# Seven block products of sums in fourteen pairs of three products

**Profiler page.** How to read it: one execution, slowest core, us unless ns; L and a number is a source line. 1 busy time by engine, 2 the same in 40 slices (tenths; PEclk the granted TensorE clock), 3 DMA queues, 4 the chain that set the end, 5 groups by cost and what they waited for, 6 DMA issues and landing times.

```text
span 1218.7 us, 18391 instructions
## 1 busy us (share of the span) xinstructions
PE 1209.5 (99%) x7391; PEld 1048.8 (86%) x7391; DVE 583.0 (48%) x1019; ACT 666.7 (55%) x899; POOL 896.8 (74%) x389
## 2 busy tenths in 40 slices
PE   9999999999999999999999999999999999999998
PEld 8987888888888888899999888888889878888887
DVE  6847546330356688546662254331053673334025
ACT  6873757655457665446544464444356666444433
POOL 7977468659868810868589788889867548998974
PEclk9999999999999999999999999999999999999999
DMA  9755355537746666646466766666648445676652
GB/s 302 210 162 173 105 154 161 150 103 220 210 123 180 199 209 201 199 129 183 130 175 217 255 192 190 191 189 198 199 127 281 136 120 170 191 203 185 208 166 70
DMA packets 147771, 218.32 MB, mean 179 GB/s; under 512 B 9392, under 2 KB 79591, under 8 KB 147687
## 3 DMA queue, kind: packets, MB, share of 16 engines
q1 hardware_dynamic: 144295, 209.92, 57.1%
q10 hardware_dynamic: 3392, 7.23, 1.7%
HBM read 216.08 MB, written 1.05 MB: 178 GB/s over the span
## 4 chain that ended last, share of the span: by engine, by line
PE 97%; DVE 1%; ACT 1%; DMA 0%; issue 0%; SPq 0%; DVEq 0%; ACTq 0%
PE acc L2237 17%; PE acc L2274 10%; PE acc L2275 10%; PE acc L2276 10%; PE acc L2244 9%; PE pm L2290 5%; PE acc L2281 4%; PE acc L2283 4%; PE acc L2284 4%; PE acc L2203 2%; PE acc L2204 2%; PE acc L2205 2%; PE acc L2709 1%; PE acc L2708 1%; PE acc L2452 1%; PE acc L2710 1%
## 5 line engine op out<-in xcount | busy, mean ns | idle before, releaser
L633 POOL TENSOR_TENSOR wlo<-raw,whi 128x1024 fp32r<-128x1024 f32 (+4 forms) x382 | 891.6, 2367 | 309.4 <-ACT whi L647 253.8
L647 ACT ACTIVATE whi<-raw 128x1024 fp32r<-128x1024 f32 (+4 forms) x404 | 405.9, 1029 | 249.4 <-PE acc L2276 96.7
L2237 PE MATMUL acc<-XT,whi 128*128 128x512 f32 x960 | 230.1, 391 | 2.9 <-DVE f1r L1675 2.7
L2237 PEld LDWEIGHTS acc<-XT,whi 128*128 128x128 f32 x960 | 176.2, 188 | 38.1 <-DVE f1r L1675 3.1
L2244 PEld LDWEIGHTS acc<-XT,wlo 128*128 128x128 f32 x960 | 123.3, 191 | 4.8
L2244 PE MATMUL acc<-XT,wlo 128*128 128x256 f32 x960 | 124.8, 283 | 0.0
L2274 PE MATMUL acc<-whi,XT 128*128 128x512 f32 (+4 forms) x296 | 112.6, 380 | 0.1
L2281 PE MATMUL acc<-XT,whi 128*128 128x256 f32 x392 | 111.9, 285 | 0.0
L2283 PE MATMUL acc<-XT,whi 128*128 128x256 f32 x392 | 110.9, 283 | 0.0
L2284 PE MATMUL acc<-XT,wlo 128*128 128x256 f32 x392 | 110.9, 283 | 0.0
L2275 PE MATMUL acc<-wlo,XT 128*128 128x512 f32 (+4 forms) x296 | 110.0, 372 | 0.0
(11 more groups left out here) (493 smaller groups left out, 2140.1 us busy)
## 6 DMA issues: line engine op xcount, KB each, us to landing
raw<-in_w_in SPq DMA_DIRECT2D x68, 512.0 KB, 3.9
raw<-in_w_ff SPq DMA_DIRECT2D x64, 512.0 KB, 3.8
raw<-in_w_gate SPq DMA_DIRECT2D x44, 512.0 KB, 3.9
raw<-in_w_up SPq DMA_DIRECT2D x44, 512.0 KB, 3.8
raw<-in_w_down SPq DMA_DIRECT2D x44, 512.0 KB, 3.9
raw<-in_w_in_mix SPq DMA_DIRECT2D x36, 512.0 KB, 3.7
raw<-in_w_branch SPq DMA_DIRECT2D x16, 512.0 KB, 3.8
raw<-in_w_out_mix SPq DMA_DIRECT2D x16, 512.0 KB, 3.4
```

What stands on the lines that cost most here:

```text
L633: nc.gpsimd.tensor_tensor(piece(wlo, u), piece(raw, u), piece(whi, u).bitcast(F32), ALU.subtract).then_inc(S["w_lo"], 1)
L647: return nc.scalar.activation(out_, in_, func, **k)
L2237: T.matmul(acc[:, n % 2, f, :], piece(whi, u)[:, i, f * P:(f + 1) * P], XT[:, :, k, :], start=k == 0, stop=False)
```

**Timings so far.**

- time, median of 3 runs: 1220.47 us (1220.22 to 1220.79)
- time of the profiled execution: 1220.47 us
- its span: 1218.7 us
- TensorE busy: 1209.5 us (99%), clock 1.00
- VectorE busy: 583.0 us (48%)
- ScalarE busy: 666.7 us (55%)
- GpSimd busy: 896.8 us (74%)
- DMA: 218.32 MB, mean 179 GB/s
- TensorE's share of the chain that ended last: 97%

**Computes.**

```python
# first block: a squared ReLU; rms_norm's 1/rms is taken behind the product, its square as a factor
x = x + square(relu(rms_norm(x, norm2_g) @ w_ff1)) @ w_ff2
# second block, layers 0 and 1
def swiglu(x, w_gate, w_up, w_down):
    return (jax.nn.silu(x @ w_gate) * (x @ w_up)) @ w_down
x = layer_norm(ALPHA * x + swiglu(x, w_ffn_gate[i], w_ffn_up[i], w_ffn_down[i]), ln_ffn_g[i], ln_ffn_b[i])
```

**Change tried.** The long product has sum pairs at 2, 3, 5, 6, 8, 9, 11 and 12 of 13 (before: six, every second pair), and each down product has its first 6 pairs mixed, with sum pairs at 2, 3 and 5. The low halves of the plain pairs between them are GpSimd's, in turn with VectorE's. The buffer `wshi`/`wslo` of the weight sums is released by TensorE in two parts, its first two sums and its last two, instead of once. The half variance of the first block moves from chunk 2 to chunk 7 of the sixteen. The down products' four gathered banks are folded into X before the layer norm, with ALPHA applied there.

```diff
-MIXED = 13
-SUMS = (2, 4, 6, 8, 10, 12)
+MIXED = {"f2": 13, "fd0": 6, "fd1": 6}
+SUMS = {"f2": (2, 3, 5, 6, 8, 9, 11, 12), "fd0": (2, 3, 5), "fd1": (2, 3, 5)}
...
-            g.append((f"fd{i}_{c}", f"w_down{i}", KF2, c * W, W, "T"))
+            g.append((f"fd{i}_{c}", f"w_down{i}", KF2, c * W, W, "M"))
...
# GpSimd
-                if u in own_lows:
+                if any(u in own for own in own_lows):
                     continue
-                if u == own_lows[-1] + 1:
+                if u - 1 in [own[-1] for own in own_lows]:
                     pool.wait_ge(S["w_lo"], u)
...
# ScalarE, behind the unit that follows a sum pair
-            def sum_highs(s):
+            def sum_highs(stage, s):
+                g, wsum = SUM_FIRST[stage] + s, sums_of[stage][0]
                 if s == 0:
-                    act.wait_ge(S["w_used"], landed(f"f1_{DFF // HW - 1}"))
-                else:
-                    act.wait_ge(S["u_used"], s)
-                for half in range(2):
-                    act.wait_ge(S["u_sum"], 2 * s + half + 1)
+                    act.wait_ge(S["w_used"], landed(tokens_free[stage]))
+                for part in range(2):
+                    if s:
+                        act.wait_ge(S["u_used"], 2 * g - 1 + part)
+                    act.wait_ge(S["u_sum"], 2 * g + part + 1)
...
# VectorE
+            def mixed_lows(stage):
+                wsum = sums_of[stage][0]
+                for p in SUMS[stage]:
+                    left, right = pair_units(stage, p)
+                    g = SUM_FIRST[stage] + SUMS[stage].index(p)
+                    v.wait_ge(S["w_hi"], right + 1)
+                    if g:
+                        v.wait_ge(S["u_lo"], 2 * g)
+                    b11, b21, b12, b22 = (piece(raw, u)[:, i, :] for u in (left, right) for i in range(UK))
+                    V.tensor_tensor(wsum[:, 0, :], b11, b12, ALU.add)
+                    link(V.tensor_tensor(wsum[:, 1, :], b12, b22, ALU.add))
+                    V.engine_nop().then_inc(S["u_sum"], 1)
+                    link(V.tensor_tensor(wsum[:, 2, :], wsum[:, 0, :], b22, ALU.add))
+                    V.tensor_tensor(wsum[:, 3, :], wsum[:, 2, :], b21, ALU.add).then_inc(S["u_sum"], 1)
+                    v.wait_ge(S["w_lo"], left)
+                    low_half(left)
+                    low_half(right, slice(1, UK))
+                    for part in range(2):
+                        v.wait_ge(S["u_hi"], 2 * g + part + 1)
+                        at = slice(2 * part, 2 * part + 2)
+                        V.tensor_tensor(wslo[:, at, :], wsum[:, at, :], wshi[:, at, :].bitcast(F32), ALU.subtract)\
+                            .then_inc(S["u_lo"], 1)
+                v.wait_ge(S["u_used"], 2 * (SUM_FIRST[stage] + len(SUMS[stage])))
...
             for c in range(DFF // HW):
                 v.wait_ge(S["w_used"], landed(f"f1_{c}"))
...
-                if c == 2:
+                if c == 7:
                     v.wait_ge(S["rstd"], 2)
                     link(half_variance(0, NT, ss[:, 0:NT], D, 1e-6))
...
-                if c in SUMS:
+                made = token_sums("f2", c, f1s) if c in SUMS["f2"] else None
...
# VectorE, second block, at the end of each of the eleven chunks
+                    made = token_sums(f"fd{i}", c, hm) if c in SUMS[f"fd{i}"] else None
                     V.tensor_tensor(Hlo[:, 2 * c:2 * c + 2, :], hm, Hhi[:, 2 * c:2 * c + 2, :].bitcast(F32),
                                     ALU.subtract).then_inc(S["h_lo"], 1)
+                    if made:
+                        split_sums(*made)
+                mixed_lows(f"fd{i}")
...
+                def scaled_fold(t, c, bank):
+                    x = X[:, t, c * W:(c + 1) * W]
+                    return V.scalar_tensor_tensor(out=x, in0=x, scalar=1.0 if bank else ALPHA, in1=pm[:, bank, :],
+                                                  op0=ALU.mult, op1=ALU.subtract if c else ALU.add)
+                link(fold(scaled_fold))
...
# TensorE, sum pair
                 three(pm[:, 3, :], *sum_side(1), wshi[:, 0, :], wslo[:, 0, :], opens, ends)
-                three(pm[:, 2, :], *sum_side(0), wshi[:, 1, :], wslo[:, 1, :], opens, ends)
-                pe.wait_ge(S["u_lo"], 2 * s + 2)
+                three(pm[:, 2, :], *sum_side(0), wshi[:, 1, :], wslo[:, 1, :], opens, ends).then_inc(S["u_used"], 1)
+                pe.wait_ge(S["u_lo"], 2 * g + 2)
...
# TensorE, down products
-                product(f"fd{i}_0", Hhi, Hlo, ready=lambda j: (S["h_lo"], n * i + j + 1))
-                product(f"fd{i}_1", Hhi, Hlo, 0, KF2 // UK - APART - 1)
+                mixed_pairs(f"fd{i}", Hhi, Hlo, lambda p: (S["h_lo"], n * i + p + 1))
+                product(f"fd{i}_1", Hhi, Hlo, MIXED[f"fd{i}"], KF2 // UK - APART - 1)
```

More of the change, by code:

```diff
@@ L61 @@
 STEP = {"T": UK, "F": UK, "B": 2 * UK}
-MIXED = 13
-SUMS = (2, 4, 6, 8, 10, 12)
+MIXED = {"f2": 13, "fd0": 6, "fd1": 6}
+SUMS = {"f2": (2, 3, 5, 6, 8, 9, 11, 12), "fd0": (2, 3, 5), "fd1": (2, 3, 5)}
+SUM_FIRST = {"f2": 0, "fd0": len(SUMS["f2"]), "fd1": len(SUMS["f2"]) + len(SUMS["fd0"])}
 PARTIAL = ("aq0a", "aka", "mo0a", "mo1a", "ao0a", "ao1a", "ao0b", "ao1b")
@@ L150, in gemm_plan @@
         if mode == "M":
+            mixed = MIXED[name[:-2]]
             if c0 == 0:
-                units += [(w, UK * p, UK, col, W) for p in range(MIXED) for col in (0, W)]
-            units += [(w, UK * p, UK, c0, W) for p in range(MIXED, kt // UK)]
+                units += [(w, UK * p, UK, col, W) for p in range(mixed) for col in (0, W)]
+            units += [(w, UK * p, UK, c0, W) for p in range(mixed, kt // UK)]
             left[n % 2] += 1
@@ L375, in build @@
         f1q = sb("f1q", [P, NT, D], where=m2)
[L376 to L379, removed]
+        fShi = sb("fShi", [P, len(SUMS["f2"]), 4, P], F32R, m2)
+        fSlo = sb("fSlo", [P, len(SUMS["f2"]), 4, P], F32R, m2)
         m2.close()
@@ L420, in build @@
         pwt = sb("pwt", [P, 2, NT, W], where=m4)
+        hsum = sb("hsum", [P, 4, BANK], where=m4)
+        hShi = sb("hShi", [P, len(SUMS["fd0"]), 4, P], F32R, m4)
+        hSlo = sb("hSlo", [P, len(SUMS["fd0"]), 4, P], F32R, m4)
         m4.close()
@@ L474, in build @@
             s_acc s_eac s_xe s_st s_stc s_yo s_yod b_row b_e0 b_e b_m b_y b_yd y_ss y_n c_out c_hi c_lo
-            u_sum u_hi u_lo u_used f1_s ln_in ln_sum ln_rs xh h_x h_g h_hi h_lo a_kd g_x g_s x_end t_half x7_t x7_f x7_c x7_b q_in act_seq dve_seq out_done""".split()
+            u_sum u_hi u_lo u_used x_sum ln_in ln_sum ln_rs xh h_x h_g h_hi h_lo a_kd g_x g_s x_end t_half x7_t x7_f x7_c x7_b q_in act_seq dve_seq out_done""".split()
         S = {n: sem(n) for n in names}
@@ L497, in build, with pair_units @@
         wshi, wslo = (XT[:, i].rearrange("p k t -> p (k t)").rearrange("p (j n) -> p j n", n=BANK) for i in range(2))
-        def pair_units(p):
-            at = chunks["f2_0"][2] - (DFF // P // UK - MIXED) - 2 * MIXED + 2 * p
+        f1sum = f1q[:].rearrange("p t d -> p (t d)").rearrange("p (j n) -> p j n", n=BANK)
+        sums_of = {"f2": (f1sum, fShi, fSlo), "fd0": (hsum, hShi, hSlo), "fd1": (hsum, hShi, hSlo)}
+        tokens_free = {"f2": f"f1_{DFF // HW - 1}", "fd0": f"fu0_{DFF2 // HW - 1}", "fd1": f"fu1_{DFF2 // HW - 1}"}
+        def pair_units(stage, p):
+            _, first, end, _, _, _, _ = chunks[f"{stage}_0"]
+            at = end - (end - first - MIXED[stage]) - 2 * MIXED[stage] + 2 * p
             return at, at + 1
-        own_lows = range(pair_units(SUMS[0])[0], pair_units(MIXED)[0])
-        sum_high_at = {pair_units(p)[1] + 1: s for s, p in enumerate(SUMS)}
-        sum_pairs = {pair_units(p)[1]: s for s, p in enumerate(SUMS)}
+        own_lows = [range(pair_units(stage, p)[0], pair_units(stage, p + 1)[0]) for stage in MIXED for p in SUMS[stage]]
+        sum_rights = {pair_units(stage, p)[1]: (stage, s) for stage in MIXED for s, p in enumerate(SUMS[stage])}
         def landed(name):
@@ L663, in high_halves @@
                         act.wait_ge(S["w_used"], u - SPLIT + 1)
-                    if u in sum_pairs:
+                    if u in sum_rights:
                         fn(piece(whi, u)[:, 1, :], piece(raw, u)[:, 1, :], ACT.Copy).then_inc(S["w_hi"], 1)
@@ L668, in high_halves @@
                     split[0] += 1
-                    if u in sum_high_at:
-                        sum_highs(sum_high_at[u])
-            def sum_highs(s):
+                    if u - 1 in sum_rights:
+                        sum_highs(*sum_rights[u - 1])
+            def sum_highs(stage, s):
+                g, wsum = SUM_FIRST[stage] + s, sums_of[stage][0]
                 if s == 0:
-                    act.wait_ge(S["w_used"], landed(f"f1_{DFF // HW - 1}"))
-                else:
-                    act.wait_ge(S["u_used"], s)
-                for half in range(2):
-                    act.wait_ge(S["u_sum"], 2 * s + half + 1)
```

(95 more changed lines are left out.)

**Forecast.** TensorE was taken to bound the kernel, its time being matmul time plus a few waits for VectorE. The terms summed as 1220.5 - 5.5 + 4.7 + 1.1 = 1220.8 us, no change, range 1216.5 to 1224.0.

**Effect.** The edit cost 1.1% of the run time.

The changed kernel took 1234.12 us (median of four runs, 1234.02 to 1236.13) against 1220.63 us for the kernel before; the ratio is 1.0112, 95% interval [1.0099, 1.0125]: 1.1% slower, where no change was forecast.

A forecast was written before the change was run, and what follows sets the result against it.

The forecast's parts named there:

- What is saved: Long and down products: eight more sum pairs, each 0.68 us shorter than a plain pair, 5.5 us less.
- The first feed-forward chunks: Sixteen chunks of the first feed-forward product: VectorE falls behind and TensorE waits about 4.7 us more.
- the half variance: Moved from chunk 2 to chunk 7, where VectorE is some 4.5 us late: 5.5 us to the chunk's copy.
- The long product: Mixed pairs: two sum pairs at 7.2 us of VectorE nearly fill TensorE's 15.0 us; 1.1 us of waits added.
- The down products, "nothing": Only pairs 2 and 3 adjoin, VectorE mostly idle, final folding hidden behind five remaining units: no time added.
- The rival named for slower: Adjacent sum pairs with one weight-sum buffer stall TensorE half a microsecond in all fourteen: about 1225 us; slower had chance 0.26.

**Why the prediction was wrong.**

Main cause of the measured outcome: while GpSimd subtracts with both operands in SBUF, VectorE's operations that have both inputs in SBUF stand still, and the other way round. The change makes these two run side by side. VectorE's time for three pairs of the long product (two sum pairs and a plain one) rose to 17.93 us against the 15.0 that TensorE needs, and TensorE waited. With GpSimd's subtraction between the sum pairs cut to 8 of 1024 columns, the kernel took 1220.11 us instead of 1234.12: 14.0 us hang on it. With that subtraction given back to VectorE, and nothing left out, it took 1223.87 us. With only that subtraction moved to GpSimd in the kernel before, whose sum pairs do not adjoin, it took 1223.30 us against 1220.48.

Point by point:

- **What is saved: right.** 24 matmuls fewer at 0.228 us are 5.5 us. With GpSimd's subtraction cut, the first down product took 44.2 us against 46.3, which is the 2.05 us that three sum pairs should save.
- **The first feed-forward chunks: right in kind, wrong in size.** Forecast were chunks with token sums (7.05 us of VectorE each) behind one another, the half variance on top of a backlog of some 4.5 us at chunk 7, and from it one wait of nearly 6 us and two of 1.3 where there were 2.7. Added up, these make 5.9 us more, not the 4.7 that went into the sum; with 5.9 the prediction's own terms give 1222.0 us. Measured, the long product began 3.2 us later. The backlog was there: VectorE came to the half variance at 384.65 us, 4.3 us after TensorE had ended the chunk (at 380.35). The half variance was mis-sized: from its first operation to the chunk's copy it took 387.98 - 384.65 = 3.33 us, not 5.5, and the wait was 3.55 us. After it TensorE ran at a granted clock of 0.57 over 6.7 us, which was not in the sum; sixteen matmuls took 2.7 us longer, and the two waits of 1.3 did not come. This loss mostly stood in for waiting. With GpSimd's later subtraction cut, the same wait of 3.55 us was followed by a clock of 0.75, the sixteen matmuls took 5.52 us, TensorE waited another 0.72 us, and the long product began at 431.07 us against 431.15.
- **The long product: this step failed.** The prediction took VectorE's 48.8 us of busy time for its cost per sum pair, found that two sum pairs nearly fill the 15.0 us, and added 1.1 us of waits. Those durations had been read where GpSimd was mostly idle, 9.13 us busy in 56. The change sets it to work in that very stretch, and each plain pair then puts about 4.2 us of standing still into VectorE's durations (4.56 for 2.35 us, 2.70 for 0.69). Lost were 75.8 - 65.8 = 10.0 us. With GpSimd's subtraction cut in the plain pairs, 1.9 us were lost, and 1.33 of them was one wait at pair 12, where GpSimd still subtracts in full and VectorE's pair of subtractions again took 4.56 us. All else comes to about 0.6 us, where 1.1 had been put.
- **The down products, "nothing": failed for the same reason.** VectorE was busy 35.88 of 47.20 us in the first of them, so it has slack in the whole stage, but not around its plain pair 4. Its two subtractions XT<-hsum took 6.28 us there, and TensorE waited 0.73 and 1.67 us. 2.9 us were lost in the first (47.2 against 44.3); the same for the second is what remains of the span and was not read by itself.
- **The rival named for slower**, adjoining sum pairs with one buffer costing half a microsecond each, was not the cause: with both unchanged and only GpSimd's subtraction cut, the kernel was level with the one before. Its price was also added up wrongly: fourteen times 0.5 us on top of 1220.8 is 1227.8 us, or 1226.7 in place of the 1.1 of waits, and not about 1225.

The kernel with the subtraction cut came out close to the forecast (1220.11 us against 1220.8), but partly by luck: 3.2 us stand where 4.7 was put and 1.9 where 1.1 was.

The trace of the kernel before held the sign. At pair 12, the last sum pair, GpSimd took up its subtractions again, and VectorE's two subtractions for the low halves of the weight sums took 6.17 us instead of 2.35:

```profile
485.58 2.41 POOL L633 TENSOR_TENSOR wlo<-raw,whi 128x1024 fp32r<-128x1024 f32 x1 [54.15 <-DVE wlo L1699]
488.18 13.61 POOL L633 TENSOR_TENSOR wlo<-raw,whi 128x1024 fp32r<-128x1024 f32 x5 [0.19 <-ACT whi L647]
```
```profile
486.24 6.17 DVE L1724 TENSOR_TENSOR XT<-wsum,XT 128x1024 fp32r<-128x1024 f32 x2 [0.74 <-ACT XT L647]
```

Nothing waited for it there, so it cost nothing. A second sign lay in the half variance itself, whose 5.5 us the prediction carried to chunk 7 in full, with only a remark that the small operations might run quicker there. GpSimd was subtracting beside it before the change, with one subtraction ending at 355.67 us and the next at 358.06. Two of VectorE's small operations ended just behind these moments. After the change GpSimd was idle when they ran:

```profile
354.27 1.45 DVE L1672 TENSOR_TENSOR rs<-rs 128x2 f32<-128x2 f32 x1
355.75 2.33 DVE L1673 TENSOR_SCALAR rs<-rs 128x2 f32<-128x2 f32 x1
```
```profile
387.58 0.16 DVE L1733 TENSOR_TENSOR rs<-rs 128x2 f32<-128x2 f32 x1
387.78 0.17 DVE L1734 TENSOR_SCALAR rs<-rs 128x2 f32<-128x2 f32 x1
```

So most of the 5.5 us was waiting for GpSimd, and that is why the term came out at 3.33 us; of these, 2.03 us were again one small operation, which ended as GpSimd's subtraction did. The second of the operations shown reads only one tensor and was held up all the same.

The Trainium skill states this rule, in "SBUF — State Buffer", section "Who interferes with whom": a VectorE instruction with two SBUF inputs contends with a GpSimd instruction that reads SBUF, not with one that only writes it, and the lock is exclusive: the one that comes second waits until the first has finished. The runs agree: VectorE's two subtractions took 4.56 us beside GpSimd's subtraction and 2.35 us beside fills with zeros that GpSimd made in its place (that kernel took 1219.88 us). By that section a VectorE instruction with at most one input in SBUF is free, unless it runs in a mode that uses both of its ports. That agrees for the sixteen subtractions FFlo<-pm,FFhi with one input in PSUM, the matmuls' result memory: they took 0.691 to 0.693 us in the changed kernel, with GpSimd busy around them. Of the small operation with one input that took 2.33 us, no trace shows the mode.

Open: what moving the half variance is worth by itself was not tried, and what makes up the last 0.6 us of the long product was not separated.

**What to carry to other kernels.**

Before handing work from VectorE to an idle GpSimd, look at what both will be doing at the same moment: where both read two SBUF operands, the work isn't shared but queued, and here giving 2.35 us of it back to VectorE shortened VectorE's period by 2.1 us. Durations hold for the company in which they were measured; look in the trace for one place where the two engines already overlap, and read the longest duration of an operation and not its mean. The same holds for a small step that looks fixed: two operations on two columns took 3.78 us together beside GpSimd and 0.33 us without it. Where an engine has just kept pace, two heavy steps in a row and an extra step in the middle of a backlog cost what the average hides.

**What the runs showed of the hardware.**

- The durations fit an exclusion instruction by instruction, and both sides pay: two GpSimd subtractions of 128x1024 took 6.65 us beside VectorE, where two took 4.77 us (at 430.75 us of the run in which VectorE makes all low halves of the mixed pairs) without VectorE's two-input work beside them, and VectorE's pair took 4.56 us for 2.35. It appeared as busy time on both and not as idle time.
- One wait of 3.55 us on TensorE was followed by a lower clock, 0.57 in the mean over the next stretch, that is, mostly its lower level of 1.2 GHz; it was back at 1.00 in the following one. The stretches, and below them the second one in the run with GpSimd's subtraction cut, where the same wait left 0.75:

```profile
383.80:389.40 5.60, 2.10 (x17) 1.86 (x15) 5.35 (x11) 0.00 (x0) 2.86 (x2) 0.89 0.56 164
389.30:396.00 6.70, 6.55 (x18) 5.21 (x19) 2.81 (x6) 6.25 (x9) 3.70 (x2) 0.57 0.10 30
396.00:402.00 6.00, 6.00 (x38) 5.35 (x38) 4.19 (x9) 2.75 (x5) 5.77 (x3) 1.00 0.76 224
```
```profile
389.30:396.00 6.70, 6.62 (x27) 5.51 (x28) 2.81 (x6) 6.33 (x10) 3.78 (x2) 0.75 0.10 30
```
```profile
389.38 5.52 PE L2271 MATMUL acc<-XT,whi 128*128 128x512 f32 x16 [3.55 <-DVE f1r L1739]
425.40 3.92 PE L2271 MATMUL acc<-XT,whi 128*128 128x512 f32 x16 [0.72 <-DVE f1r L1739]
```

Over the mixed pairs of the long product, with waits of up to 1.3 us each, the clock was 1.00.
